# Moving the rounded weights of a 20-stage float32 kernel to other byte distances from the tensors that TensorE reads with them

## The chip, the cores and the metric

The kernel runs on one core of one Trainium2 chip. The metric is the device time of one execution in microseconds (us), as the median of several executions.

## The reference, cut to what matters

Two transformer-like blocks run behind each other on one sequence of 256 tokens and a model width of 1024, all in float32. The first block has four gated feed-forward networks (FFN), a gated linear recurrence mixer, a latent-attention mixer and two gated side inputs. The second block has two mixers more and two feed-forward networks with a short convolution.

```python
def _swiglu(h, w_in, w_out):
    gate, up = jnp.split(h @ w_in, 2, axis=-1)
    return (jax.nn.silu(gate) * up) @ w_out

    for li in range(DEPTH):
        g = norm_gains[li]
        x = x + 0.5 * _swiglu(_rmsnorm(x, g[0]), ffn_w_in[li, 0], ffn_w_out[li, 0])
        h = _rmsnorm(x, g[1])
        if li < N_A_LAYERS:
            x = x + _hgrn2_mixer(h, a_w_in[li], lower_bounds[li], a_out_gain[li], a_w_out[li])
        else:
            ...
            x = x + _mla_mixer(h, positions, k_nope, k_rope, v, ...)
        x = x + 0.5 * _swiglu(_rmsnorm(x, g[2]), ffn_w_in[li, 1], ffn_w_out[li, 1])
        gate = jax.nn.sigmoid((_rmsnorm(x, g[3]) @ ple_w_gate[li]).astype(jnp.float32))
        x = x + (gate * (p[li] @ ple_w_in[li]).astype(jnp.float32)).astype(x.dtype)
```

Nearly all of the arithmetic is the products `h @ w`, where h has 256 rows and w is used once.

## The kernel before, in words

**Precision.** TensorE multiplies in a reduced form of float32 (the type `float32r`). Each operand is therefore split into a rounded part, whose name ends in `_hi`, and the rest, whose name ends in `_lo`. One tile of weights (128x128) times one slice of activations (128x256) takes three matmuls: hi times hi, hi times lo, and lo times hi. These are lines L379, L380 and L381 in `channel_tile`, where the weight tile is the stationary operand (loaded into the array) and the activations are the moving operand (streamed through it). In `token_tile` (L389 to L391) it is the other way round: the activations are loaded and the weights stream. Every matmul has a weight load of its own.

**The stream of weights.** The weights arrive in units of up to 16 tiles (1 MB) by DMA into one of three slots `raw0` to `raw2`. ScalarE rounds a unit into `w_hi` (L325), VectorE (L351) or GpSimd (L2618) takes the difference into `w_lo`, and TensorE then uses the tiles of the unit in order. The semaphores `raw_landed`, `hi_ready`, `lo_ready` and `unit_used` hand a slot from one to the next.

**The activations.** `x_hi` and `x_lo` hold the normalized residual stream, eight slices of 256 columns, and are read by the first product of most stages. `h_hi` and `h_lo` hold two slices of a hidden layer, and are read by the second product, whose sums stay in `acc`. `c_hi` and `c_lo` stand beside them and hold a latent. `q_both` and `x_lo_2` are a second pair for x in the stages behind a side input and for the third FFN, and `q_both` also holds the queries of the latent attention. In the profile, buffer numbers are left out of names, so `x_lo_2` reads as `x_lo`, and `w_hi0` as `w_hi`.

**The loops.** An FFN is a loop of 10 rounds of 144 matmuls: two units of the first product (96 matmuls on x), then one unit of the second (48 on h), without a stop between them. There are six such loops, four in the first block and two (named conv) in the second.

**The layout.** Tensors stand in SBUF in the order in which they are declared, each rounded up to 32 bytes for a partition. `raw`, `x`, `x_hi`, `x_lo`, all `h` and `c`, `q_both` and `x_lo_2` have whole multiples of 256 bytes, so they all start at the same place modulo 256. `par` (1996 bytes, takes 2016), `cst` (15876, takes 15904), two of 16 bytes (each takes 32) and three of 1024 bytes stand between them and the weights. 2016 + 15904 + 64 is 64 modulo 256, so before the change each weight tensor starts 64 bytes behind each activation tensor, modulo 256. The tiles of a unit are 512 bytes apart and the slices 1024, so this distance is that of every pair of operands on L379 to L381.

Of the kernel before, what the change touches and what calls it, by code (L numbers as in the profile page):

```python
# [26 lines left out]
P = 128  # L27
# [171 lines left out]
def build(nc, weights, xT, pT, positions, params, pool_w, w_a2, consts, level_mask, out, phases=PHASES):  # L199
# [17 lines left out]
    with ExitStack() as ctx:  # L217
# [7 lines left out]
        def sb(name, shape, dt=F32):  # L225
            return ctx.enter_context(nc.sbuf_tensor(name, shape, dt))
# [9 lines left out]
        x = sb("x", [P, KD, SEQ])  # L236
        x_hi = sb("x_hi", [P, KD, SEQ], F32R)
        x_lo = sb("x_lo", [P, KD, SEQ], F32R)
        h_hi = sb("h_hi", [P, 2, SEQ], F32R)
        h_lo = sb("h_lo", [P, 2, SEQ], F32R)  # L240
        h_val = sb("h_val", [P, 2, SEQ])
        c_hi = sb("c_hi", [P, 2, SEQ], F32R)
        c_lo = sb("c_lo", [P, 2, SEQ], F32R)
        q_both = sb("q_both", [P, KD, SEQ], F32R)
        x_lo_2 = sb("x_lo_2", [P, KD, SEQ], F32R)
        par = sb("par", [P, N_PARAMS])
# [3 lines left out]
        sumsq = sb("sumsq", [P, SEQ])  # L250
        ln_ms = sb("ln_ms", [P, SEQ])
        ln_tok = sb("ln_tok", [P, 2 * TB])
        w_hi = [sb(f"w_hi{s}", [P, SLOT_TILES * P], F32R) for s in range(SLOTS)]
        w_lo = [sb(f"w_lo{s}", [P, SLOT_TILES * P], F32R) for s in range(SLOTS)]
        tmp = sb("tmp", [P, 8, SEQ])
# [2446 lines left out]
def declare_and_build(nc, shapes, phases=PHASES):  # L2702
    ap = {n: nc.dram_tensor(n, shape, dt, kind="ExternalInput").ap() for n, (shape, dt) in shapes.items()}
    out = nc.dram_tensor("out", (P, KD, SEQ), F32, kind="ExternalOutput").ap()
    weights = {s.name: ap["w_" + s.name.replace(".", "_")] for s in segments(phases)[0].values()}
    build(nc, weights, ap["xT"], ap["pT"], ap["positions"], ap["params"], ap["pool_w"], ap["w_a2"], ap["consts"],
          ap["level_mask"], out, phases)
# [108 lines left out]
```

## Time and profile before

| | |
|---|---|
| median of 3 runs | 1814.97 us |
| lowest and highest of them | 1812.74 and 1818.12 us |
| span of the profiled execution | 1825.6 us |
| mean granted TensorE clock in it | 0.990 of full speed |
| PE / PEld / DVE / ACT / POOL busy | 96 / 94 / 65 / 52 / 19 % |

The profiled execution is one more execution than the three runs. The profile gives its span, from the first to the last instruction, and not a time of its own measured as the runs' is; the span alone is 10.6 us above the median. PE is TensorE's matmuls, PEld its weight loads, DVE VectorE, ACT ScalarE and POOL GpSimd. A matmul's end is modelled and overlaps with the next one's start, so the distance between starts (the pitch) is what a matmul costs, and the stated duration is not.

### The profile page before, as it was taken

Reading aid. Unit: us, or ns where it says so; the run is one execution under the profiler, and the core shown is the slowest. Engines: PE = TensorE matmul, PEld = TensorE weight load, DVE = VectorE, ACT = ScalarE, POOL = GpSimd, SP = SyncE. Lnnn points to the kernel's source line nnn. Section 1 sums busy time; section 2 is a strip of 40 time slices with the busy share of each in tenths; the row PEclk is TensorE's granted clock in tenths of the full one; section 3 lists DMA queues with packets and bytes.
Section 4 is the critical chain, followed back from the end, with each engine's and each line's share of the span. In section 5 each row is a group of like instructions: output and inputs, shape, how many; then the busy total and the mean of one; then the engine's idle time right before and its main releaser. Section 6 shows DMA issues by size and latency. Waiting matters only on the chain.

```text
span 1825.6 us, 36701 instructions
## 1 busy us (share of the span) xinstructions
PE 1757.0 (96%) x14498; PEld 1721.6 (94%) x14498; DVE 1191.0 (65%) x1765; ACT 957.9 (52%) x1100; POOL 351.8 (19%) x280
## 2 busy tenths in 40 slices
PE   7999989989999899999999999989899999989998
PEld 7999989989999899998998999988899999989998
DVE  6655589976565665556456555665487776567776
ACT  5444667775444754444345444465455455655553
POOL 2000500030004600026663000566400011020001
PEclk9999999999999999999999999999999999999999
DMA  6656323335555365543434555434245454345552
GB/s 217 209 184 243 132 96 116 116 116 186 201 187 190 111 224 190 201 144 133 138 138 148 187 188 185 173 120 154 97 162 206 165 192 139 116 162 184 185 205 92
DMA packets 45168, 298.25 MB, mean 163 GB/s; under 512 B 5024, under 2 KB 5408, under 8 KB 15920
## 3 DMA queue, kind: packets, MB, share of 16 engines
q1 hardware_dynamic: 45104, 297.38, 46.0%
q8 instruction: 42, 0.69, 0.2%
q14 instruction: 22, 0.18, 0.0%
HBM read 296.31 MB, written 1.05 MB: 163 GB/s over the span
## 4 chain that ended last, share of the span: by engine, by line
PE 82%; DVE 10%; ACT 4%; issue 3%; DMA 1%; POOL 0%; SPq 0%; DVEq 0%; ACTq 0%
PE wk L379 15%; PE wk L380 15%; PE wk L381 15%; PE acc L379 8%; PE acc L380 8%; PE acc L381 8%; DVE x_lo L457 1%; PE wk L391 1%; PE wk L390 1%; PE wk L389 1%; PE wk L1043 1%; DVE sumsq L690 1%; DVE x L422 1%; ACT w_hi L325 1%; DVE w_lo L351 1%
## 5 line engine op out<-in xcount | busy, mean ns | idle before, releaser
L325 ACT ACTIVATE w_hi<-raw 128x2048 fp32r<-128x2048 f32 (+5 forms) x300 | 533.3, 1787 | 406.6 <-PE wk L381 337.7
L380 PE MATMUL wk<-x_lo,w_hi 128*128 128x256 f32 x2560 | 718.3, 281 | 0.0
L379 PE MATMUL wk<-x_hi,w_hi 128*128 128x256 f32 x2208 | 627.4, 284 | 21.4 <-DVE x_lo L457 16.5
L2618 POOL TENSOR_TENSOR w_lo<-raw,w_hi 128x512 fp32r<-128x512 f32 (+1 forms) x274 | 351.0, 1315 | 1459.0 <-ACT w_hi L325 1458.9
L381 PE MATMUL wk<-x_hi,w_lo 128*128 128x256 f32 x2208 | 620.6, 281 | 0.0
L351 DVE TENSOR_TENSOR w_lo<-raw,w_hi 128x2048 fp32r<-128x2048 f32 (+2 forms) x218 | 484.1, 2222 | 169.0 <-ACT w_hi L325 168.8
L380 PEld LDWEIGHTS wk<-x_lo,w_hi 128*128 128x128 f32 x2560 | 484.3, 189 | 0.3
L379 PEld LDWEIGHTS wk<-x_hi,w_hi 128*128 128x128 f32 x2208 | 422.9, 192 | 27.6 <-DVE x_lo L457 18.8
L381 PEld LDWEIGHTS wk<-x_hi,w_lo 128*128 128x128 f32 x2208 | 419.5, 190 | 0.0
L379 PE MATMUL acc<-h_hi,w_hi 128*128 128x256 f32 x1376 | 391.3, 284 | 16.3 <-DVE h_lo L2207 4.7
L380 PE MATMUL acc<-h_lo,w_hi 128*128 128x256 f32 x1376 | 387.7, 282 | 0.0
L381 PE MATMUL acc<-h_hi,w_lo 128*128 128x256 f32 x1376 | 387.3, 281 | 0.0
L379 PEld LDWEIGHTS acc<-h_hi,w_hi 128*128 128x128 f32 x1376 | 264.1, 192 | 18.7 <-DVE h_lo L2207 5.3
L381 PEld LDWEIGHTS acc<-h_hi,w_lo 128*128 128x128 f32 x1376 | 263.0, 191 | 0.0
L380 PEld LDWEIGHTS acc<-h_lo,w_hi 128*128 128x128 f32 x1376 | 262.1, 191 | 0.3
L379 PE MATMUL wk<-q_both,w_hi 128*128 128x256 f32 x448 | 126.0, 281 | 2.5 <-DVE q_both L1660 1.8
L381 PE MATMUL wk<-q_both,w_lo 128*128 128x256 f32 x448 | 124.2, 277 | 0.0
L819 ACT ACTIVATE h_hi<-h_val 128x256 fp32r<-128x256 f32 x66 | 27.6, 418 | 182.2 <-DVE h_val L904 182.2
L869 DVE TENSOR_TENSOR work<-wk,rstd 128x512 f32<-128x512 f32 x66 | 45.6, 691 | 76.8 <-PE wk L381 76.8
L379 PEld LDWEIGHTS wk<-q_both,w_hi 128*128 128x128 f32 x448 | 84.3, 188 | 3.8 <-DVE q_both L1660 2.2
L907 DVE TENSOR_TENSOR h_lo<-h_val,h_hi 128x256 fp32r<-128x256 f32 x132 | 56.5, 445 | 45.3 <-ACT h_hi L819 35.7
L381 PEld LDWEIGHTS wk<-q_both,w_lo 128*128 128x128 f32 x448 | 84.3, 188 | 0.0
(325 smaller groups left out, 2140.5 us busy)
## 6 DMA issues: line engine op xcount, KB each, us to landing
raw<-w_ffn_loop SPq DMA_DIRECT2D x120, 1024.0 KB, 4.8
raw<-w_conv_loop SPq DMA_DIRECT2D x60, 1024.0 KB, 4.8
raw<-w_mla_loop SPq DMA_DIRECT2D x18, 768.0 KB, 4.2
raw<-w_hgrn_loop SPq DMA_DIRECT2D x10, 896.0 KB, 4.5
raw<-w_ple_gate SPq DMA_DIRECT2D x8, 1024.0 KB, 4.7
raw<-w_odd_loop SPq DMA_DIRECT2D x10, 768.0 KB, 4.3
raw<-w_even_loop SPq DMA_DIRECT2D x6, 1024.0 KB, 4.8
raw<-w_odd_proj SPq DMA_DIRECT2D x6, 1024.0 KB, 4.8
```

Of the source, the lines that this page charges most:

```text
L325: nc.scalar.activation(w_hi[slot][:, 0:n], raw[slot][:, 0:n], ACT.Copy).then_inc(S("hi_ready"), 1)
L351: nc.vector.tensor_tensor(w_lo[slot][:, 0:n], raw[slot][:, 0:n], w_hi[slot][:, 0:n].bitcast(F32), ALU.subtract).then_inc(S(f"lo_ready{slot ...
L379: nc.tensor.matmul(dst, hi, a_hi, start=start, stop=False, skip_group_check=True)
L380: nc.tensor.matmul(dst, hi, a_lo, start=False, stop=False, skip_group_check=True)
L381: return nc.tensor.matmul(dst, lo, a_hi, start=False, stop=stop, skip_group_check=True)
L389: nc.tensor.matmul(dst_of(b), a_hi[:, tok], hi, start=start and b == 0, stop=False, skip_group_check=True)
L390: nc.tensor.matmul(dst_of(b), a_hi[:, tok], lo, start=False, stop=False, skip_group_check=True)
L391: last = nc.tensor.matmul(dst_of(b), a_lo[:, tok], hi, start=False, stop=True, skip_group_check=True)
L819: nc.scalar.activation(h_hi[:, 0, :], h_val[:, 0, :], ACT.Copy).then_inc(S("h_hi_ready"), 1)
L869: nc.vector.tensor_tensor(ff_up[:, :, o:o + SEQ], bank[1], over_tokens(rstd[:, :], 2), ALU.mult).then_inc(S("up_read"), 1)
L907: nc.vector.tensor_tensor(h_lo[:, k, :], h_val[:, k, :], h_hi[:, k, :].bitcast(F32), ALU.subtract).then_inc(S("h_lo_ready"), 1)
L2618: last = nc.gpsimd.tensor_tensor(w_lo[slot][:, a:b], raw[slot][:, a:b], w_hi[slot][:, a:b].bitcast(F32), ALU.subtract)
```

## The change

Three tensors that nothing reads or writes are declared between the others, and move all that stands behind them: 224 bytes behind `x_lo`, 192 behind `c_lo`, and 32 ahead of the first `w_hi`.

```diff
@@ -236,11 +236,13 @@
         x = sb("x", [P, KD, SEQ])
         x_hi = sb("x_hi", [P, KD, SEQ], F32R)
         x_lo = sb("x_lo", [P, KD, SEQ], F32R)
+        sb("gap_x_h", [P, 56])
         h_hi = sb("h_hi", [P, 2, SEQ], F32R)
         h_lo = sb("h_lo", [P, 2, SEQ], F32R)
         h_val = sb("h_val", [P, 2, SEQ])
         c_hi = sb("c_hi", [P, 2, SEQ], F32R)
         c_lo = sb("c_lo", [P, 2, SEQ], F32R)
+        sb("gap_h_x2", [P, 48])
         q_both = sb("q_both", [P, KD, SEQ], F32R)
         x_lo_2 = sb("x_lo_2", [P, KD, SEQ], F32R)
         par = sb("par", [P, N_PARAMS])
@@ -250,6 +252,7 @@
         sumsq = sb("sumsq", [P, SEQ])
         ln_ms = sb("ln_ms", [P, SEQ])
         ln_tok = sb("ln_tok", [P, 2 * TB])
+        sb("gap_x2_w", [P, 8])
         w_hi = [sb(f"w_hi{s}", [P, SLOT_TILES * P], F32R) for s in range(SLOTS)]
         w_lo = [sb(f"w_lo{s}", [P, SLOT_TILES * P], F32R) for s in range(SLOTS)]
         tmp = sb("tmp", [P, 8, SEQ])
```

| weights behind, modulo 256 bytes | before | with the change |
|---|---|---|
| `x_hi`, `x_lo` (and `raw`, `x`) | 64 | 0 |
| `h_hi`, `h_lo`, `c_hi`, `c_lo` | 64 | 32 |
| `q_both`, `x_lo_2` | 64 | 96 |
| `tmp`, `zero`, `work` among themselves and to the weights | as they are | as they are |

No instruction is added, taken away or moved: on every engine the same operations stand in the same order, with other line numbers (up by 3 behind the third strip).

## Rows read from the trace of the kernel before

**Rows 1.** The page: busy time and share of the span of each engine, then the chain.

```profile
PE 1757.0 (96%) x14498; PEld 1721.6 (94%) x14498; DVE 1191.0 (65%) x1765; ACT 957.9 (52%) x1100; POOL 351.8 (19%) x280
...
PE 82%; DVE 10%; ACT 4%; issue 3%; DMA 1%; POOL 0%; SPq 0%; DVEq 0%; ACTq 0%
```

**Rows 2.** Groups by line and form: count, busy us, mean ns, idle before.

```profile
L379 PE MATMUL wk<-x_hi,w_hi 128*128 128x256 f32 x2208 | 627.4, 284 | 21.4 <-DVE x_lo L457 16.5 <-issue 2.1 <-PE acc L412 1.0
L379 PE MATMUL acc<-h_hi,w_hi 128*128 128x256 f32 x1376 | 391.3, 284 | 16.3 <-DVE h_lo L2207 4.7 <-DVE h_lo L907 4.1 <-DVE h_lo L2505 3.8
L379 PE MATMUL wk<-q_both,w_hi 128*128 128x256 f32 x448 | 126.0, 281 | 2.5 <-DVE q_both L1660 1.8 <-DVE work L861 0.7
L379 PE MATMUL acc<-q_both,w_hi 128*128 128x256 f32 x128 | 36.5, 285 | 4.8 <-POOL w_lo L2618 3.8 <-DVE x_lo L457 0.9
L379 PE MATMUL wk<-c_hi,w_hi 128*128 128x256 f32 x64 | 18.3, 286 | 0.0
```

**Rows 3.** Timeline from 399.87 us: start us, duration us, engine, line, operation.

```profile
399.87 0.28 PE L379 MATMUL acc<-h_hi,w_hi 128*128 128x256 f32 x1
399.88 0.19 PEld L380 LDWEIGHTS acc<-h_lo,w_hi 128*128 128x128 f32 x1
399.99 0.28 PE L380 MATMUL acc<-h_lo,w_hi 128*128 128x256 f32 x1
399.99 0.19 PEld L381 LDWEIGHTS acc<-h_hi,w_lo 128*128 128x128 f32 x1
```

**Rows 4.** Windows inside the six FFN loops: length, busy and count of each engine.

```profile
50.00:200.00 150.00, 150.00 (x1276) 150.00 (x1276) 84.30 (x74) 63.23 (x55) 9.20 (x7) 1.00 0.56 200
425.00:575.00 150.00, 150.00 (x1326) 150.00 (x1325) 87.44 (x72) 63.34 (x55) 2.84 (x3) 1.00 0.55 195
655.00:805.00 150.00, 150.00 (x1326) 150.00 (x1326) 87.44 (x72) 63.50 (x55) 3.31 (x3) 1.00 0.53 189
1003.00:1153.00 150.00, 150.00 (x1276) 150.00 (x1275) 86.01 (x72) 62.91 (x54) 0.00 (x0) 1.00 0.53 191
1337.00:1487.00 150.00, 150.00 (x1276) 150.00 (x1275) 112.72 (x145) 77.96 (x89) 0.00 (x0) 1.00 0.51 182
1650.00:1800.00 150.00, 150.00 (x1276) 150.00 (x1275) 112.65 (x145) 77.99 (x89) 0.00 (x0) 1.00 0.51 185
```

**Rows 5.** Groups on PE from 425 to 575 us (second FFN).

```profile
L380 PE MATMUL wk<-x_lo,w_hi 128*128 128x256 f32 x298 | 82.3, 276 | 0.0
L380 PE MATMUL acc<-h_lo,w_hi 128*128 128x256 f32 x144 | 39.8, 276 | 0.0
```

**Rows 6.** Groups on PE from 1003 to 1153 us (fourth FFN).

```profile
L380 PE MATMUL wk<-x_lo,w_hi 128*128 128x256 f32 x282 | 79.3, 281 | 0.0
L380 PE MATMUL acc<-h_lo,w_hi 128*128 128x256 f32 x144 | 40.5, 281 | 0.0
```

**Rows 7.** L380 from 825 to 975 us (latent attention): count, duration ns min/median/max.

```profile
L380 PE MATMUL acc<-h_lo,w_hi x112: 275/277/283, 865.5 to 970.4; 128*128 128x256 f32 x112
L380 PE MATMUL wk<-q_both,w_hi x96: 276/281/283, 835.5 to 953.8; 128*128 128x256 f32 x96
```

**Rows 8.** Groups on PE of two lines with plain float32 operands, whole span.

```profile
L1777 PE MATMUL wk<-work 128*128 128x256 f32 x32 | 9.6, 381 | 0.0
L1781 PE MATMUL wk<-k_rope,work 128*128 128x256 f32 x32 | 9.6, 381 | 0.0
```

**Rows 9.** Groups on PE of `token_tile` from 1571 to 1578 us.

```profile
L390 PE MATMUL wk<-w_lo,x_hi 128*128 128x256 f32 x16 | 4.5, 280 | 0.0
L391 PE MATMUL wk<-w_hi,x_lo 128*128 128x256 f32 x16 | 4.5, 279 | 0.0
```

**Rows 10.** Groups on DVE and ACT from 1337 to 1487 us (a conv loop).

```profile
L351 DVE TENSOR_TENSOR w_lo<-raw,w_hi 128x2048 fp32r<-128x2048 f32 x27 | 61.7, 2287 | 11.6 <-ACT w_hi L325 11.6
...
L325 ACT ACTIVATE w_hi<-raw 128x2048 fp32r<-128x2048 f32 x26 | 48.9, 1908 | 30.7 <-PE wk L381 30.7
```

## The prediction

> **What bounds the kernel now.** I read the busy shares and the chain first. PE and its weight loads are busy 96% and 94% of the span, the next engine 65%, and the chain that ended last is PE for 82% [rows 1]. The groups show that TensorE hardly waits: ahead of L379, the only line of a triple that can wait, the idle time is 21.4 + 16.3 + 2.5 + 4.8 = 45 us of 1825.6 [rows 2]. So the time is the number of matmuls times their pitch. The counts follow from L379, since each triple has one [rows 2]: 3 x 2208 = 6624 matmuls read the pair x, 3 x 1376 = 4128 read h, 3 x (448 + 128) = 1728 the second pair, and 3 x 64 = 192 read c, together 12,672 of TensorE's 14,498.
>
> A weight load starts within 0.01 us of the matmul ahead of it [rows 3]: while the 256 columns of one matmul stream, the weights of the next are read. These are the two reads whose distance the change alters.
>
> The view that matters most is the one of equal windows inside the six FFN loops, 150 us each, none with idle time and all with clock 1.00 [rows 4]. Two of them hold 1326 matmuls and four hold 1276. That is 150 / 1326 = 113.1 ns and 150 / 1276 = 117.6 ns: two levels of pitch, 4.4 ns apart, with nothing in between. The operations are the same and so is every distance (64 bytes modulo 256). The durations tell the levels apart too, 276 against 281 ns, for x and for h alike [rows 5, 6]. Outside the loops both levels stand beside each other: in the latent attention one group on h has a median of 277 and a maximum of 283, one on the queries a minimum of 276 and a median of 281 [rows 7]. So a stream takes one of two levels and keeps it through all 1440 matmuls of a loop, over the change from x to h and back, and other engines don't set it: ScalarE is busy 63.34 us where 1326 are done and 63.23 us where 1276 are, and GpSimd 2.84 and 3.31 us in the two short ones, 0 to 9.20 us in the four long ones [rows 4].
>
> How much is in play: the four long loops are 5760 matmuls at 117.6 ns. The other 12,672 - 8640 = 4032 stand at both levels, by rows 7 about half each, which is my choice. Long are then 5760 + 2016 = about 7800, short 2880 + 2016 = about 4900. All at the short level would take 7800 x 4.4 ns = 34 us from this execution, all at the long one add 4900 x 4.4 ns = 22 us.
>
> The sum is made against the profiled execution, whose span is 10.6 us above the median of the runs. One loop at the other level is 1440 x 4.4 ns = 6.3 us, so two loops more at the long level would account for it. If the levels are drawn anew in each execution, the median one has some 5400 long and 7300 short ones, and the two sums become 24 and 32 us. That is an estimate from these rows, and I keep both pairs: 24 to 34 us to win, 22 to 32 us to lose.
>
> **The change part by part.** No instruction is removed, added or moved, so no wait is added and no queue is passed. 448 bytes for a partition are used and never touched. What can change is how long an operation takes whose two addresses now stand otherwise to each other.
>
> *TensorE, x pair, 64 to 0 bytes* (6624 matmuls, the largest term). No matmul of this kind at another distance is in the trace in number. The nearest row is plain float32, streamed at half the rate: L1777 reads two operands that start at the same place modulo 256, L1781 two that are 64 bytes apart, and 32 matmuls of each take 381 ns [rows 8]. That says zero. The reverse arrangement, where weights stream and x is loaded, has the opposite distance (192 in place of 64) and sits at 279 to 280 ns [rows 9], inside the range of the two known levels. That too speaks against an effect of distance. The bounds are the two levels: -4.4 ns each for those at the long level, +4.4 ns for those at the short one, and I take 0, the value of the row that compares the two distances directly.
>
> *h and c, 64 to 32* (4320) and *second pair, 64 to 96* (1728): no row at these distances. I bound them by the same two levels and take 0 for the same reason. Should the distance fix the level, the three groups might go different ways: h alone is at most 4320 x 4.4 = 19 us, the second pair at most 7.6 us.
>
> *ScalarE, VectorE, GpSimd.* Rounding a unit reads `raw` and writes `w_hi`, and the difference reads both; the distance goes from 64 to 0. In a conv loop L351 takes 2287 ns and L325 1908 ns [rows 10]. VectorE is busy 112.7 of 150 us there and 85 to 87 elsewhere [rows 4]. A unit of 16 tiles lasts 48 x 113.1 = 5.4 us on TensorE, so 37 us of slack over 27 differences let each grow by 1.4 us, 60%, before VectorE becomes the bound. I cost this at nothing: the matmuls hide it. Without that cover, 5% more on 27 x 6 differences would be about 19 us.
>
> The sum is 1815 + 0 = 1815 us; I say 1814, since no term has a sign.
>
> The Trainium skill (SBUF — State Buffer, "Who interferes with whom") says that TensorE has two independent read ports, one for the moving operand and one for the weight load, and never waits on anyone; by that rule the strips do nothing and the sum stays at 1815. The trace agrees in that other engines' work leaves the levels alone [rows 4], but the rule doesn't explain why there are two levels. The same skill (TensorE: Matmul & The Clock Gate, "Back-to-back issue gap") gives columns / 2.4 + 2.5 ns, an estimate of 109.2 ns for 256 columns; no window here reaches it, the nearest has 113.1 ns. If it were reached everywhere, the kernel would be some 70 us shorter.
>
> **The rivals.**
>
> *The new distances free the streams of the long level (faster).* For it: two levels in the same code, locked for 1440 matmuls, look like two reads that meet in step, and where they meet should depend on their addresses. A matmul can run at 113.1 ns with everything else equal, so 117.6 is avoidable. Against it: rows 8 and 9. Time: 1815 less 24 to 34 us, 1781 to 1791, say 1786.
>
> *The new distances put every stream on the long level (slower).* One mechanism: at a distance of 0 the matmul and the load beside it begin on the same place modulo 256, meet at their start each time, and no stream can slip past. The place is L379 to L381 on x; it decides the sign once more than about half of the 6624 are long, since that is where they stand now. If h and the second pair follow, it costs 22 to 32 us: 1837 to 1847. If x alone went one step further up, to about 122 ns, that would be 6624 x 4.4 = 29 us, which is the same time, 1844. For it: x is the group with the most matmuls and 0 is the most regular distance. Against it: L1777, again at distance 0, is no longer than L1781.
>
> *The groups go different ways.* x one way and h the other, with switches between them every 96 matmuls. The terms largely cancel: 1800 to 1830.
>
> *The level is drawn at the start of each stream* (my forecast). It is set when a stream starts again after a stop, and kept. Then the strips only redraw it, and a median moves by what one loop is worth. Own range: 1807 to 1823, from the spread of the three runs (-2.2 to +3.1 us) and one loop (6.3 us).
>
> **How the numbers follow.** My forecast has 0.45, the faster rival 0.24, the slower one 0.21, the mixed one 0.10. The rows that compare distances are few and of another kind, so they carry the forecast only a little beyond a half of the rest. 0.3% is 5.4 us, which is about what a measurement of this kernel can tell from no change. Within the forecast I give 0.75 to a difference below that (0.34) and split the rest (0.055 each side), since one loop at another level is 6.3 us. The mixed case gives 0.03 to each sign and 0.04 to no change. Faster: 0.24 + 0.055 + 0.03, about 0.33; within: 0.34 + 0.04 = 0.38; slower: 0.21 + 0.055 + 0.03, about 0.29. The range runs from 1785, which takes in most of the faster rival, to 1839, the near end of the slower one; it leaves out about 2 in 10, the far ends of both.
>
> **What would show it.** In the profile after, the same windows of 150 us: 1326 and 1276 both present, in loops of x and h alike, would bear out the forecast. 1326 in all six would be the faster rival, 1276 in all six the slower one, and a count above 1326 or below 1276 a level that before doesn't have. Since x and h alternate in a loop, a mean duration for x that differs from that for h in one window would show that distance sets the level for a group. L351 and L325 within 2% of 2287 and 1908 ns would show that the other engines are indifferent. The prediction is wrong if the levels turn out to be tied to the distance at all, in either direction, and the first thing to be wrong would be that plain float32 at half the rate stands for these matmuls.

## The result and the profile after

The changed kernel takes 1857.29 us (median of 3 runs, 1854.87 to 1858.30), the kernel before 1814.97 us. The ratio is 1.0227, 95% interval 1.0183 to 1.0271. It is slower by 42.3 us.

The span of the profiled execution is 1856.5 us, 30.9 us over that of before. This execution's own time is 1858.30 us, 1.8 us above its span; the profiled execution of before was, by the same 1.8 us, about 12.4 us above the median of its runs. So 30.9 + 12.4 - 1.0 = 42.3 us. The busy line and the chain, to be read beside [rows 1]:

```profile
PE 1791.5 (96%) x14498; PEld 1759.2 (95%) x14498; DVE 1189.9 (64%) x1765; ACT 957.5 (52%) x1100; POOL 351.8 (19%) x280
...
PE 83%; DVE 10%; ACT 4%; issue 3%; DMA 1%; POOL 0%; SPq 0%; DVEq 0%; ACTq 0%
```

PE has 34.5 us more of busy time with the same 14,498 matmuls, and its weight loads 37.6 us more; VectorE, ScalarE and GpSimd are within 1.1 us of before. The idle time ahead of L379, now L382, is as it was: 20.8 + 16.2 + 2.5 + 4.0 us. (The groups are those of [rows 2]; last column the idle time before.)

```profile
L382 PE MATMUL wk<-x_hi,w_hi 128*128 128x256 f32 x2208 | 632.7, 287 | 20.8 <-DVE x_lo L460 14.3 <-issue 3.6 <-PE acc L415 1.4
L382 PE MATMUL acc<-h_hi,w_hi 128*128 128x256 f32 x1376 | 392.3, 285 | 16.2 <-DVE h_lo L2210 4.8 <-DVE h_lo L910 3.6 <-DVE h_lo L1344 3.3
L382 PE MATMUL wk<-q_both,w_hi 128*128 128x256 f32 x448 | 127.5, 285 | 2.5 <-DVE q_both L1663 1.8 <-DVE work L864 0.7
L382 PE MATMUL acc<-q_both,w_hi 128*128 128x256 f32 x128 | 37.3, 292 | 4.0 <-POOL w_lo L2621 3.5 <-DVE x_lo L460 0.4
```

The windows of 150 us inside FFN loops answer to [rows 4] (columns: window, length, busy and count of PE, PEld, DVE, ACT, POOL, clock, DMA share, GB/s). The loop of the fourth FFN is left out, because its window holds a short stop.

```profile
50.00:200.00 150.00, 150.00 (x1259) 150.00 (x1258) 83.44 (x69) 61.19 (x53) 9.10 (x7) 1.00 0.55 199
430.00:580.00 150.00, 150.00 (x1259) 150.00 (x1259) 84.61 (x71) 61.76 (x54) 0.00 (x0) 1.00 0.53 186
670.00:820.00 150.00, 150.00 (x1269) 150.00 (x1268) 86.55 (x71) 61.16 (x54) 0.00 (x0) 1.00 0.51 184
1365.00:1515.00 150.00, 150.00 (x1259) 150.00 (x1258) 110.55 (x143) 77.67 (x89) 0.00 (x0) 1.00 0.50 181
1680.00:1830.00 150.00, 150.00 (x1259) 150.00 (x1258) 110.62 (x144) 78.18 (x89) 0.00 (x0) 1.00 0.50 182
```

Where before two loops held 1326 and four 1276, now every loop on x holds 1259 and the one on the second pair 1269. A window counts also the two or three matmuls that began ahead of it and reach into it. With 2.4 of them taken off, 1326 is a pitch of 150 / 1323.6 = 113.3 ns, 1276 is 117.8, 1269 is 118.4 and 1259 is 119.4. All pitches from here on are worked out so. Both levels of before are gone, and what stands in their place is longer than either.

Inside one loop, a block on h (the first line of the next fence, 5.5 us) and two blocks on x (9.6 us each) show the two groups apart:

```profile
504.20:509.70 5.50, 5.50 (x49) 1.00 0.49 177
511.00:520.60 9.60, 9.60 (x82) 1.00 0.46 168
527.50:537.10 9.60, 9.60 (x82) 1.00 0.53 201
```

x has 9.6 us / 79.6, between 120 and 121 ns, and h 5.5 us / 46.6 = 118 ns, within the one matmul that so short a window can't resolve. Measured from the first start to the last of a whole block, it is 119.8 to 119.9 ns for x and 118.3 ns for h. From 430 to 580 us the durations differ too, and before they did not [rows 5, 6]:

```profile
L383 PE MATMUL wk<-x_lo,w_hi 128*128 128x256 f32 x275 | 77.8, 283 | 0.0
L383 PE MATMUL acc<-h_lo,w_hi 128*128 128x256 f32 x144 | 40.5, 281 | 0.0
```

The loops account for most of it: five x 1440 x 119.4 + 1440 x 118.4 ns = 1030 us, against 4 x 1440 x 117.8 + 2 x 1440 x 113.3 = 1005 us in the profiled execution of before, 25 of the 30.9 us. The two plain float32 lines of [rows 8] still equal each other, in duration and in pitch (218 ns between starts on either line, before and after), and the other engines' work has kept its duration [rows 10]. The groups of the two lines over the whole span:

```profile
L1780 PE MATMUL wk<-work 128*128 128x256 f32 x32 | 9.6, 380 | 0.0
L1784 PE MATMUL wk<-k_rope,work 128*128 128x256 f32 x32 | 9.6, 380 | 0.0
```

VectorE's and ScalarE's split of the weights, from 1365 to 1515 us:

```profile
L354 DVE TENSOR_TENSOR w_lo<-raw,w_hi 128x2048 fp32r<-128x2048 f32 x26 | 59.4, 2285 | 11.5 <-ACT w_hi L328 11.5
...
L328 ACT ACTIVATE w_hi<-raw 128x2048 fp32r<-128x2048 f32 x26 | 49.2, 1911 | 32.4 <-PE wk L384 32.4
```

### The profile page after: what moved, and what is told of

Read it like the earlier page. It is cut to its first block, busy times and chain, and to the rows that moved or that the text cites. A ratio compares the mean times of both kernels' runs of the same rounds, so it can differ in the third digit from the quotient of the medians.

```text
span 1856.5 us, 36701 instructions
## 1 busy us (share of the span) xinstructions
PE 1791.5 (96%) x14498; PEld 1759.2 (95%) x14498; DVE 1189.9 (64%) x1765; ACT 957.5 (52%) x1100; POOL 351.8 (19%) x280
## 4 chain that ended last, share of the span: by engine, by line
PE 83%; DVE 10%; ACT 4%; issue 3%; DMA 1%; POOL 0%; SPq 0%; DVEq 0%; ACTq 0%
PE wk L382 16%; PE wk L383 15%; PE wk L384 15%; PE acc L382 8%; PE acc L383 8%; PE acc L384 8%; DVE x_lo L460 1%; PE wk L393 1%; PE wk L394 1%; PE wk L392 1%; PE wk L1046 1%; DVE sumsq L693 1%; DVE x L425 1%; ACT w_hi L328 1%; DVE w_lo L354 1%
## 5 line engine op out<-in xcount | busy, mean ns | idle before, releaser
L383 PE MATMUL wk<-x_lo,w_hi 128*128 128x256 f32 x2560 | 725.8, 284 | 0.0
L382 PE MATMUL wk<-x_hi,w_hi 128*128 128x256 f32 x2208 | 632.7, 287 | 20.8 <-DVE x_lo L460 14.3
L384 PE MATMUL wk<-x_hi,w_lo 128*128 128x256 f32 x2208 | 626.9, 284 | 0.0
L383 PEld LDWEIGHTS wk<-x_lo,w_hi 128*128 128x128 f32 x2560 | 492.2, 192 | 0.2
L382 PEld LDWEIGHTS wk<-x_hi,w_hi 128*128 128x128 f32 x2208 | 425.5, 193 | 26.0 <-DVE x_lo L460 15.5
L384 PEld LDWEIGHTS wk<-x_hi,w_lo 128*128 128x128 f32 x2208 | 425.6, 193 | 0.0
L382 PE MATMUL acc<-h_hi,w_hi 128*128 128x256 f32 x1376 | 392.3, 285 | 16.2 <-DVE h_lo L2210 4.8
L382 PEld LDWEIGHTS acc<-h_hi,w_hi 128*128 128x128 f32 x1376 | 261.3, 190 | 18.4 <-DVE h_lo L2210 5.4
L382 PE MATMUL wk<-q_both,w_hi 128*128 128x256 f32 x448 | 127.5, 285 | 2.5 <-DVE q_both L1663 1.8
L382 PEld LDWEIGHTS wk<-q_both,w_hi 128*128 128x128 f32 x448 | 84.5, 189 | 3.8 <-DVE q_both L1663 2.2
```

The costliest lines, as they stand in the source:

```text
L382: nc.tensor.matmul(dst, hi, a_hi, start=start, stop=False, skip_group_check=True)
L383: nc.tensor.matmul(dst, hi, a_lo, start=False, stop=False, skip_group_check=True)
L384: return nc.tensor.matmul(dst, lo, a_hi, start=False, stop=stop, skip_group_check=True)
```

## The experiments

### One part of the change at a time, and all of the shift with no change of distance

The strips, in place of the three of the change:

```diff
# x_only_0: weights 0 behind x, 64 behind the others
+        sb("gap_x_h", [P, 48])
# h_only_32: weights 32 behind h and c, 64 behind the others
+        sb("gap_x_h", [P, 8])
+        sb("gap_h_x2", [P, 56])
# x2_only_96: weights 96 behind the second pair, 64 behind the others
+        sb("gap_h_x2", [P, 56])
+        sb("gap_x2_w", [P, 8])
# all_moved_448: every tensor 448 bytes further, every distance 64
+        sb("gap_ahead", [P, 112])
         raw = [sb(f"raw{s}", [P, SLOT_TILES * P]) for s in range(SLOTS)]
```

> One strip of 192 bytes ahead of h: weights 0 bytes behind the x pair, 64 behind h and the second pair as before. Theory A (each group's pitch is set by its own distance): the matmuls on x run at a pitch of about 119.9 ns as in the changed kernel, those on h and the second pair stay at 113 to 118 ns; 6624 matmuls times (119.9 - 116) ns, some 26 to 30 us over the kernel before, 1841 to 1845. Rival B (what costs is the switch between two distances inside a stream): x alone at 0 also switches, so the loops lose the same as in the changed kernel, +35 us or more. Rival C (it is where the tensors stand in all, not the distance): no rule, the gain or loss has no relation to the group.

> Strips of 32 and 224 bytes: weights 32 bytes behind h and c, 64 behind x and the second pair as before. Theory A: 4320 matmuls on h and c at about 118.3 ns in place of about 116.0, +10 us, 1825; x stays at its two levels. Rival B (the switch costs): +30 us or more, and x too leaves the pitches 113 and 118.

> Strips of 224 and 32 bytes: weights 96 bytes behind the second pair alone. Theory A: 1728 matmuls at about 118.4 ns in place of about 114.4, +7 us, 1822, seen above all in the loop of the third FFN. Rival B: the loss is in the switches of that one loop and the same for h in it as for the pair. The three parts should add up to the 42 us measured for all of them, if the groups are independent.

> One strip of 448 bytes ahead of everything: every tensor stands 448 bytes further, as the weights do in the changed kernel, and every distance is 64 as before. Theory A: same as before, within 0.3%, with both levels 113.1 and 117.6 ns. Rival C (the place, not the distance): slower by up to 42 us. It also shows whether the same loops take the long level as in the kernel before; if the level is drawn anew, others will.

| | median us (runs) | before on the same chip (25 runs) | ratio, 95% interval |
|---|---|---|---|
| x_only_0 | 1834.43 (4) | 1813.56 | 1.0115 (1.0055 to 1.0175) |
| h_only_32 | 1819.16 (10) | 1813.56 | 1.0022 (0.9989 to 1.0056) |
| x2_only_96 | 1818.55 (10) | 1813.56 | 1.0019 (0.9991 to 1.0048) |
| all_moved_448 | 1817.34 (10) | 1813.56 | 1.0023 (0.9987 to 1.0060) |

x alone costs 20.9 us, half of the whole, in an interval that excludes no change. The other two and the control can't be told from before by their times. Their windows can. Here are blocks of x (9.6 us) and of h (4.6 and 5.5 us) in the second FFN's loop, first of x_only_0, then of h_only_32:

```profile
502.40:512.00 9.60, 9.60 (x83) 1.00 0.50 190
513.60:518.20 4.60, 4.60 (x43) 1.00 0.46 187
```

```profile
502.20:511.80 9.60, 9.60 (x88) 1.00 0.48 178
512.10:517.60 5.50, 5.50 (x49) 1.00 0.58 197
```

With x at 0, x runs at 119 to 120 ns and h, still at 64, at 113 ns. With h at 32, h runs at 118 ns as in the changed kernel, and x, still at 64, at 112 to 113 ns (by whole blocks 119.8 and 113.7 ns, then 118.2 and 113.7 ns). So each group has the pitch of its own distance (theory A) and the switch between distances is not what costs (rival B falls). In x2_only_96, only the loop of the third FFN has a count that before doesn't, 1270, and its neighbours have 1276 and 1326:

```profile
425.00:575.00 150.00, 150.00 (x1276) 150.00 (x1275) 83.23 (x71) 61.70 (x53) 4.84 (x4) 1.00 0.52 184
660.00:810.00 150.00, 150.00 (x1270) 150.00 (x1269) 83.87 (x70) 60.56 (x52) 2.75 (x3) 1.00 0.51 179
1345.00:1495.00 150.00, 150.00 (x1326) 150.00 (x1325) 113.50 (x146) 81.98 (x93) 4.29 (x4) 1.00 0.52 190
```

all_moved_448 keeps both levels with everything 448 bytes further, so the place is not what matters (rival C falls), but other loops take them: the second FFN is long, and the first, the fourth and the two conv loops, long in [rows 4], are short. That is one long loop of six where the profile of before has four.

```profile
46.00:196.00 150.00, 150.00 (x1326) 150.00 (x1325) 89.26 (x79) 64.75 (x57) 11.47 (x9) 1.00 0.59 212
418.00:568.00 150.00, 150.00 (x1276) 150.00 (x1275) 87.36 (x73) 61.70 (x55) 0.00 (x0) 1.00 0.53 191
1002.00:1152.00 150.00, 150.00 (x1326) 150.00 (x1325) 90.53 (x76) 64.54 (x57) 0.00 (x0) 1.00 0.56 198
```

That the level at 64 is drawn anew in each execution is inferred from the spread, since each kernel has one profile. The 25 runs of before lie between 1804.42 and 1830.64 us, where the three at first spread over 5.4 us; the 10 of h_only_32 lie between 1815.91 and 1822.66, and the 4 of x_only_0 between 1832.26 and 1834.68.

The three parts add up to 20.9 + 5.6 + 5.0 = 31.5 us, not to the 42 that were expected of them, and x_only_0 stayed below its 26 to 30 us. The last two terms lie within their own noise. But the profiles also show a reason: in x_only_0 every block of 48 on h behind x is at 113.7 ns, in all five loops that read x at 0, and in h_only_32 every block of 96 on x, or on the second pair, is at 113.7 ns, where four loops of six were long in the profile of before. These two parts cost their group and free the other. That is no rule for every distance. In the third FFN of x2_only_96, h stays on the long level in every round, though the pair at 96 runs ahead of it. These are the first matmul of a block of 48 on h and the first of the block on the pair behind it, 5.65 us / 48 = 117.7 ns apart:

```profile
725.45 0.28 PE L381 MATMUL acc<-h_hi,w_hi 128*128 128x256 f32 x1
731.10 0.28 PE L381 MATMUL wk<-q_both,w_hi 128*128 128x256 f32 x1
```

The pair itself is at 118.7 ns there. The change leaves no group at 64 that could be freed.

### The map of distances

One strip ahead of `w_hi` gives all groups the same distance; for 48 and 80 the six weight tensors are slices of one, 16 bytes in:

```diff
# uniform_96: strip of 32 bytes; 128: 64; 160: 96; 192: 128; 224: 160; 32: 224
+        sb("gap_x2_w", [P, 8])
# uniform_48 (with a strip of 224 bytes) and uniform_80 (with none)
-        w_hi = [sb(f"w_hi{s}", [P, SLOT_TILES * P], F32R) for s in range(SLOTS)]
-        w_lo = [sb(f"w_lo{s}", [P, SLOT_TILES * P], F32R) for s in range(SLOTS)]
+        w_all = sb("w_all", [P, 2 * SLOTS * SLOT_TILES * P + 4], F32R)
+        w_hi = [w_all[:, 4 + s * SLOT_TILES * P:4 + (s + 1) * SLOT_TILES * P] for s in range(SLOTS)]
+        w_lo = [w_all[:, 4 + (SLOTS + s) * SLOT_TILES * P:4 + (SLOTS + s + 1) * SLOT_TILES * P] for s in range(SLOTS)]
```

> One strip of 64 bytes ahead of the weights: they stand 128 bytes behind x, h and the second pair alike. Theory A1 (distance sets the pitch, and repeats every 128 bytes): like 0, about 119.8 ns in every loop, some 12,700 matmuls x (119.8 - 115.5), +55 us over the kernel before. Theory A2 (it repeats every 256 bytes): a value of its own, which may be as low as 113.1 ns everywhere, some 25 us less than before.

> One strip of 128 bytes ahead of the weights, distance 192 everywhere. Theory A1 (period 128): like 64, both levels 113.3 and 117.8 ns, time as before within the spread of its runs. Theory A2 (period 256): a value of its own.

> One strip of 32 bytes ahead of the weights, distance 96 everywhere. If the distance alone sets the pitch and the group doesn't matter, x and h run at about 118.4 ns, as the second pair does at 96: 12,700 x (118.4 - 115.5) = +35 us or so. If it matters which tensor it is, x and h differ from the second pair.

> One strip of 96 bytes ahead of the weights, distance 160 everywhere. Theory A1 (period 128): like h at 32, about 118.3 ns in all groups, +35 us. Theory A2: a value of its own.

> The six weight tensors are slices of one that begins 16 bytes later than declared, with a strip of 224 bytes ahead: distance 48 everywhere. Theory S (a pattern of conflicts that changes step by step with the distance): between 32 (118.2) and 64 (113.3 or 117.8), some 113 to 118 ns. Theory W (a granule of 32 bytes: only which 32 bytes matters): as 32, about 118.2 ns in all loops, 1840.

> The same with no strip: distance 80 everywhere. Theory W (32-byte granule): as 64, both levels 113.3 and 117.8 ns drawn for each stream, time as before. Theory S: between 64 and 96 (117.3 or 118.7 ns), possibly without the long level: then 113.3 everywhere and 1790 to 1800 us.

> One strip of 160 bytes, distance 224 everywhere. Completes the map by 32 bytes: 128, 160 and 192 gave 118.7, 120.0 and 117.8 ns, so 117 to 120 ns and 1840 to 1865 us; 113 ns would make 224 a second good distance.

> One strip of 224 bytes, distance 32 everywhere. If the group doesn't matter, x and the second pair run at the 118.2 ns that h has at 32, time about 1842. If x needs a distance of its own, they differ.

The table gives the counts of matmuls in windows of 150 us without a stop, the pitch from them, and the times. Before had a median of 1822.56 us (3 runs) beside 96, 128, 160 and 192, and of 1825.31 (15 runs) beside the other four.

| distance | counts in the loops | pitch, ns | median us (runs) | ratio, 95% interval |
|---|---|---|---|---|
| 32 | 1269, 1270 | 118.3 | 1846.46 (2) | 1.0125 (1.0008 to 1.0242) |
| 48 | 1270 or 1276 | 118.3 or 117.8 | 1841.62 (8) | 1.0098 (1.0070 to 1.0126) |
| 64 (before) | 1326 or 1276 | 113.3 or 117.8 | | |
| 80 | 1253 or 1265, 1266 | 119.9 or 118.7 | 1849.73 (2) | 1.0143 (1.0028 to 1.0258) |
| 96 | 1266 or 1280, 1281 | 118.7 or 117.3 | 1841.56 (2) | 1.0101 (1.0007 to 1.0195) |
| 128 | 1266 | 118.7 | 1851.55 (2) | 1.0156 (1.0041 to 1.0270) |
| 160 | 1252, 1253 | 120.0 | 1863.82 (2) | 1.0223 (1.0127 to 1.0319) |
| 192 | 1275, 1276 | 117.8 | 1847.20 (2) | 1.0132 (1.0036 to 1.0227) |
| 224 | 1275, 1276 or 1288 | 117.8 or 116.7 | 1833.85 (8) | 1.0050 (1.0023 to 1.0077) |

Three of the rows behind it, the first of uniform_160, then two of uniform_224:

```profile
425.00:575.00 150.00, 150.00 (x1252) 150.00 (x1251) 84.71 (x72) 61.15 (x54) 0.00 (x0) 1.00 0.54 189
```

```profile
425.00:575.00 150.00, 150.00 (x1276) 150.00 (x1275) 86.08 (x74) 63.04 (x56) 0.00 (x0) 1.00 0.54 192
1030.00:1180.00 150.00, 150.00 (x1288) 150.00 (x1287) 83.64 (x70) 62.31 (x53) 8.10 (x7) 1.00 0.53 188
```

Each row is one profiled execution, and other runs of a kernel can lie elsewhere: the two of 128 took 1846.50 and 1856.60 us, and the eight of 224 reach down from about that of its profile, 1837.57 us, to 1827.09. So a level that a row lacks is not excluded. In these profiles only 64 reaches 113.3 ns. It is not a period of 128: 192 has none of its short level, and 128 is not 0. So A1 fell and A2 held, without its hope of a better value. Nor is it a granule of 32 bytes: 80 is not 64, and 48 has a second level that 32 lacks (theory W fell). Nor does the pitch pass step by step from one neighbour to the next (theory S): 80 has 119.9 ns, more than any level of 64 or 96. Where the group doesn't matter I was right: at 32, x has what h has there, 118.3 ns, and at 96 the loops have the 118.7 ns that the second pair had, or 117.3. Every distance but 64 gave a longer median than before beside it.

### What sets the level at 64

Ahead of each FFN loop, eight matmuls more that add zero to the sums:

```diff
             pe.wait_ge(S("acc_cleared"), ffn_index[name] + 1)
+            for _ in range(8):   # 4 and 2 in ahead_4_at_0 and ahead_2_at_0
+                nc.tensor.matmul(acc[:, 0, 0:SEQ], zero[:, 0:P], zero[:, 0:SEQ], start=False, stop=False,
+                                 skip_group_check=True)
             with pe.Fori(0, NJ - 1) as j:
# ahead_8_at_64 streams xs_hi[:, 0, :] in place of zero[:, 0:SEQ]
```

> The layout of before, and ahead of each of the six FFN loops eight more matmuls that add zero times zero to the sums, with both operands in one tensor (distance 0). Theory P (at 64 the level is the phase in which a stream begins, and a run of matmuls at another distance ends on the short one, as h does behind x in x_only_0): all six loops at 113.3 ns in every execution; the extra matmuls cost 48 x 0.12 = 6 us, the long loops of before give back 6.4 us each, some three of six on average, so 10 to 15 us under the median of before, and runs that spread less. Theory R (the level is chance whatever comes ahead): both levels among the loops, and 6 us over before.

> The control: the same eight matmuls, but x streams through a loaded tile of zeros that stands 64 bytes behind it, so no distance is foreign; zero times x is added. Theory P: the loops keep both levels, since the stream begins at distance 64 as before; 6 us over before, spread as before. If mere extra matmuls freed the streams, all six loops would be short here too.

> As ahead_8_at_0 with four extra matmuls for each loop. If four at distance 0 are enough to settle the phase, all six loops are at 113.3 ns and the time is 24 x 0.12 = 3 us under ahead_8_at_0, some 5 us under before. If not, both levels come back and it is no better than before.

> As ahead_8_at_0 with two extra matmuls for each loop: 36 x 0.12 = 4 us under ahead_8_at_0 if two are enough. In ahead_8_at_0 the pitch reaches 120 ns only with the third of them, so I expect two not to settle the phase, and both levels among the loops.

| | median us (12 runs) | lowest to highest | before (23 runs) | ratio, 95% interval |
|---|---|---|---|---|
| ahead_8_at_0 | 1811.28 | 1804.73 to 1817.68 | 1813.65, 1803.83 to 1824.63 | 0.9990 (0.9969 to 1.0011) |
| ahead_8_at_64 | 1820.06 | 1803.88 to 1834.98 | the same | 1.0022 (0.9992 to 1.0051) |
| ahead_4_at_0 | 1813.94 | 1803.48 to 1820.76 | 1814.84, 1800.26 to 1822.30 | 1.0000 (0.9972 to 1.0027) |
| ahead_2_at_0 | 1817.87 | 1804.49 to 1825.28 | the same | 1.0006 (0.9972 to 1.0039) |

The ratio of ahead_8_at_64 leaves out its longest run, 1834.98 us, 1.7% above its shortest; without it the median is 1819.45 us and the highest run 1827.90.

With eight at distance 0, all six loops are short, as the windows of ahead_8_at_0 show:

```profile
46.00:196.00 150.00, 150.00 (x1326) 150.00 (x1326) 89.24 (x79) 64.74 (x57) 11.49 (x9) 1.00 0.59 212
418.00:568.00 150.00, 150.00 (x1326) 150.00 (x1325) 88.90 (x75) 65.51 (x57) 0.00 (x0) 1.00 0.56 197
650.00:800.00 150.00, 150.00 (x1326) 150.00 (x1325) 88.31 (x74) 65.00 (x55) 1.75 (x2) 1.00 0.54 193
1002.00:1152.00 150.00, 150.00 (x1326) 150.00 (x1325) 87.45 (x72) 64.25 (x55) 2.10 (x2) 1.00 0.54 194
1330.00:1480.00 150.00, 150.00 (x1326) 150.00 (x1325) 113.89 (x147) 81.99 (x92) 2.52 (x2) 1.00 0.52 186
1640.00:1790.00 150.00, 150.00 (x1326) 150.00 (x1325) 114.08 (x147) 83.34 (x94) 2.29 (x2) 1.00 0.50 182
```

The control with the same number of matmuls at 64 has four long loops of six. Its profile is of that longest run, so it shows that long loops remain possible, and not how often they come. Three of its windows:

```profile
50.00:200.00 150.00, 150.00 (x1276) 150.00 (x1275) 84.75 (x74) 62.94 (x55) 9.56 (x8) 1.00 0.56 200
425.00:575.00 150.00, 150.00 (x1326) 150.00 (x1325) 89.67 (x77) 64.51 (x57) 0.00 (x0) 1.00 0.56 197
660.00:810.00 150.00, 150.00 (x1276) 150.00 (x1275) 86.74 (x71) 61.28 (x53) 0.00 (x0) 1.00 0.52 184
```

Six short loops in one profile are no proof by themselves: all_moved_448 had five of six with nothing put ahead. What bears theory P out is this with two more things. Over 12 runs each, with the same number of matmuls, ahead_8_at_0 is shorter than its control by 8.9 us in the mean (3.7 to 14.1 with 95%; 7.5 without the longest run, 2.9 to 12.1), and its runs spread less. And the group left at 64 was short in every block of x_only_0 and h_only_32. So what comes ahead acts on the level, at least from distances 0 and 32; from 96 it didn't. The control differs in one thing more, that it streams x and not zeros. In ahead_4_at_0 one loop was long, in ahead_2_at_0 two, so four are not enough, and two neither, as expected.

In the time I was wrong: 10 to 15 us were expected and 2.4 us came, inside the interval. The 48 extra matmuls cost some 5.8 us (48 x 120 ns) of it. The 8.2 us that they then won back are what 1.3 long loops cost (an estimate, 1440 x 4.5 ns each), where I had counted on three in the median run of before. The shorter streams outside the loops still draw their level. The highest run was 1817.68 us of 12, against 1824.63 of 23 before, and the lowest did not move. So no kernel tried here beats the kernel before by more than can be measured.

## Why the prediction was wrong

**The step that failed** is the first of the change part by part: "I take 0, the value of the row that compares the two distances directly", for x, and by the same reason for h, c and the second pair. The two lines of that row are plain float32, which streams its columns at about half the rate (218 ns between starts for 256 columns), and they are equal after as before (380 and 380 ns). They don't stand for the reduced type. There, x_only_0 gives +20.9 us for x, where the sum had 0, and the profiles 119.8 ns for x, 118.3 for h and 118.7 for the second pair. I had written that the first thing to be wrong would be this substitution, and gave the case in which it is wrong no more than a little over half.

**The bounds failed too.** I bounded the unseen distances by the two levels seen at 64, 113.1 and 117.6 ns. All levels of 0, 32, 80, 128 and 160 lie above both, and so does the upper one of 48 and of 96. A level seen at one distance is no bound for another. The slower rival named the right place, x at 0, and had a pitch "to about 122 ns" in it for x, measured 119.8. But it priced either all groups at the long level or x alone above it, and in fact all groups left both levels upwards, which makes 1857 and not 1837 to 1847. The range had no room for it.

**The rule of two ports.** The Trainium skill (SBUF — State Buffer, "Who interferes with whom") holds that the moving read and the weight load have ports of their own and never wait. The measurement decides against it in this form: with nothing changed but the distance of the two operands, the loops went from 113.3 or 117.8 ns to 120.0 ns in all six (uniform_160 against before, ratio 1.0223). Whether it is a port that they share is not shown.

**What was right.** The kernel is bound by the number of matmuls times their pitch, and the pitch carries the whole result. The level at 64 holds for a whole loop, in all six of before and of all_moved_448, and it isn't tied to the loop. That it is drawn when a stream begins fits ahead_8_at_0 with its control, but rests on one profile of each and on their times. But the draw is wider than I took it: the 25 runs of before reach from 1804.42 to 1830.64 us about a median of 1813.56, where I gave 1807 to 1823 as the forecast's own range. That the profiled execution of before stood some 12 us above the median because it had drawn four long loops fits ahead_8_at_0: all six short, 5.8 us of extra matmuls, and a span of 1807.1 us, which is 24.3 us less than before without them, where four loops are worth 26. VectorE and ScalarE kept their durations within 0.2%, as costed.

**What stays open.** That two reads meet at particular addresses fits the dependence on the distance, levels that lock, and a release by a foreign distance; it does not say why x at 0 and h at 32 release the other group and the pair at 96 does not. No run looks at the reads themselves, so it is argued and not shown. Distances between 48 and 80 other than 64 were not tried, nor were any others off the multiples of 16 bytes. Why the draw falls one way or the other at the start of a stream is not known either.

## What to carry to other kernels

Where TensorE is the bound, divide a window of a stream without stops by its count of matmuls: if that pitch differs between stretches that do the same, ask how the addresses of the streamed and of the loaded operand stand to each other, and try it, since here no distance but 64 showed the short level in its profile. A layout that shares one good distance by chance can be lost by any new small tensor, so write it down beside the declarations. A row on one number format says nothing about such an effect in another, and a price seen at one address is no bound for the next.

## What the runs showed of the hardware that was not expected

- The pitch of a float32r matmul of 256 columns with a weight load beside it depended on the distance of the two operands modulo 256: 113.3 ns at best (64 bytes), 120.0 ns at worst (160 for all; 0 for x has 119.8), 5.9% apart.
- 16 bytes mattered: 48 and 80 bytes gave 117.8 to 119.9 ns in their profiles, and not the 113.3 ns of 64.
- At 64 a stream was on 113.3 or 117.8 ns for a whole loop of 1440 matmuls, and the same loops with every distance kept (all_moved_448) had it otherwise. With eight matmuls at distance 0 ahead, six loops of six were short in one profile, and 12 runs were 8.9 us shorter in the mean than 12 with the eight at distance 64.
- A group at 64 was on the short level behind x at 0 and behind h at 32 in every round (113.7 ns), and on the long one behind the pair at 96 (117.8 ns).
- Plain float32 matmuls with distances of 0 and 64 took the same 381 ns before and 380 ns after, and started 218 ns apart in both.
